# Block 0's first eight expert indices from 8 by 8 sums, and two far V tiles behind unit 2's scores

## What was changed

It reorders four far V tiles on TensorE, moves one copy on ScalarE behind the roots of the first norm, puts the load of the routing keys behind the last far tile, and rewrites the routing of block 0's first four heads: the first eight indices come from the best eight of each half score alone (8 by 8 sums), the other eight afterwards from 16 by 16 sums.

```diff
--- before.py
+++ after.py
@@ -430,6 +430,7 @@
         HALVES = [slice(0, 2 * TB), slice(2 * TB, 4 * TB)]
         WO_BEHIND = list(range(5, V0 + 5, 2))
         WARM = 32
+        FAR = [0, 3, 1, 2]
         NORMS = [("halo", 0), ("mixed", 0), ("halo", 1), ("mixed", 1), ("out", 4), ("mixed", 2), ("out", 5),
                  ("mixed", 3), ("out", 6), ("out", 7)]
         TURNS = [("halo", 0), ("mixed", 0), ("halo", 1), ("mixed", 1), ("chosen", 2), ("mixed", 2), ("chosen", 3),
@@ -500,9 +501,9 @@
             sp.dma_start(wq[:, 0:6], a["pk_wq"][0][:, 0:6]).then_inc(wq0_loaded[0], 16)
             tiles_read(sp, V0 + 4)
             sp.dma_start(wq[:, 6:8], a["pk_wq"][0][:, 6:8]).then_inc(wq0_loaded[1], 16)
-            tiles_read(sp, V0 + 5)
+            sp.dma_start(ln[:, 1:], a["ln_mid"]).then_inc(ln_mid_loaded, 16)
+            sp.wait_ge(v_done, 2 * NT)
             sp.dma_start(keys[:], a["pk_keys"][0]).then_inc(keys_loaded, 16)
-            sp.dma_start(ln[:, 1:], a["ln_mid"]).then_inc(ln_mid_loaded, 16)
             for dst, name in ((cos, "cos_q"), (sin, "sin_q"), (bias, "sw_b"), (sinks, "sw_sinks"),
                               (masks_a, "mask_a"), (masks_b, "mask_b"), (bo, "sw_bo")):
                 sp.dma_start(dst[:], a[name]).then_inc(w1_loaded, 16)
@@ -639,7 +640,7 @@
 
             def project_far(g):
 
-                at, kb = g - V0 - 4, NT - 1
+                at, kb = FAR.index(g - V0 - 4), NT - 1
                 if at == 0:
                     tile_ready(g, kb, True)
                 value_product(g, kb, 0, False)
@@ -735,7 +736,7 @@
             def turn_first(b):
 
                 pe.wait_ge(x0_ready, b + 1)
-                pe.wait_ge(v_out, 2 * NT)
+                pe.wait_ge(v_out, 2 * NT - 1)
                 if b:
                     pe.wait_ge(xt0_out, b)
                 for half in range(2):
@@ -769,6 +770,7 @@
             def half_queries(half):
 
                 pe.wait_ge(xt0_out, 1)
+                pe.wait_ge(v_out, 2 * NT)
                 for c in range(C):
                     pe.wait_ge(wq0_loaded[c // 6], 16)
                     for q, quad in enumerate(QUAD):
@@ -1033,12 +1035,12 @@
             project_near(V0 + 7)
             project_far(V0 + 4)
             values(1)
+            project_far(V0 + 7)
+            turn_out(1)
+            mix_first(1)
+            scores(2)
             project_far(V0 + 5)
             project_far(V0 + 6)
-            turn_out(1)
-            project_far(V0 + 7)
-            mix_first(1)
-            scores(2)
             turn_first(0)
             half_queries(0)
             turn_half_queries(0)
@@ -1353,8 +1355,8 @@
             take(1)
             head_root_first(1)
             copy_out(1)
+            root_first(0)
             take_projected(1, [NT - 1])
-            root_first(0)
             copy_first(0)
             exps(2)
             join_half_queries(0)
@@ -1455,40 +1457,66 @@
                     dve.tensor_tensor(gates[:, b, hh], shifted[:, hh], ginv[:, hh:hh + 1].broadcast_to([P, K]),
                                       ALU.mult).then_inc(gates_ready, 1)
 
+            def look_up_first(eight, width):
+
+                bits = width.bit_length() - 1
+                for half, (op, arg) in enumerate(((ALU.logical_shift_right, bits), (ALU.bitwise_and, width - 1))):
+                    last = own.mark(dve.tensor_scalar(half_u[:, half, eight], poss[:, 0, eight], arg, None, op))
+                own.wait(last)
+                own.link(dve.tensor_copy(rank[:, :, eight], half_u[:, :, eight]))
+                eq = cand[:, 1].rearrange("p a b -> p (a b)")[:, 0:2 * 8 * width].rearrange("p (a b c) -> p a b c", a=2, b=8)
+                own.link(dve.tensor_tensor(eq, rank[:, :, eight].unsqueeze(3).broadcast_to([P, 2, 8, width]),
+                                           iota_rank[:, 0:width].unsqueeze(1).unsqueeze(1).broadcast_to([P, 2, 8, width]),
+                                           ALU.is_equal))
+                own.link(dve.tensor_tensor(eq, eq, idf[:, :, 0, 0:width].unsqueeze(2).broadcast_to([P, 2, 8, width]),
+                                           ALU.mult))
+                own.link(dve.tensor_reduce(eij[:, :, eight], eq, AX.X, ALU.add))
+                own.link(dve.scalar_tensor_tensor(out=eidf[:, eight], in0=eij[:, 0, eight], scalar=float(NK),
+                                                  in1=eij[:, 1, eight], op0=ALU.mult, op1=ALU.add))
+                dve.tensor_scalar(eidx[:, 0, eight], eidf[:, eight], offsets[:, 0:1], None, ALU.add).then_inc(idx_ready, 1)
+
+            def sums_first(into, n):
+
+                own.link(dve.tensor_tensor(into.rearrange("p (a b) -> p a b", a=n),
+                                           top[:, 0, 0, 0:n].unsqueeze(2).broadcast_to([P, n, n]),
+                                           top[:, 1, 0, 0:n].unsqueeze(1).broadcast_to([P, n, n]), ALU.add))
+
             def route_first():
 
-
+                eights = (slice(0, 8), slice(8, 16))
+                values, left = cand[:, 0].rearrange("p a b -> p (a b)"), rest[:, 0].rearrange("p a n -> p (a n)")
+                near = values[:, 0:64]
                 dve.wait_ge(half_sc_out, 1)
-                own.wait(top16([(sc[:, half, 0], top[:, half, 0], idx[:, half, 0], rest[:, 0, half])
-                                for half in range(2)]))
-                own.mark(dve.tensor_copy(idf[:, :, 0], idx[:, :, 0]))
-                own.link(dve.tensor_tensor(cand[:, 0], top[:, 0, 0].unsqueeze(2).broadcast_to([P, K, K]),
-                                           top[:, 1, 0].unsqueeze(1).broadcast_to([P, K, K]), ALU.add))
-                values, left = cand[:, 0].rearrange("p a b -> p (a b)"), rest[:, 0].rearrange("p a n -> p (a n)")
-                for eight in (slice(0, 8), slice(8, 16)):
-                    own.link(dve.max(tops[:, 0, eight], values))
-                    last = own.mark(dve.max_index(poss[:, 0, eight], tops[:, 0, eight], values))
-                    if eight.start == 0:
-                        last = own.mark(dve.match_replace(left, tops[:, 0, eight], values, -3.0e38))
-                    else:
-                        dve.tensor_tensor(shifted[:, 0], tops[:, 0], tops[:, 0, 0:1].broadcast_to([P, K]),
-                                          ALU.subtract).then_inc(exp_in, 1)
-                    own.wait(last)
-                    for half, (op, arg) in enumerate(((ALU.logical_shift_right, 4), (ALU.bitwise_and, K - 1))):
-                        last = own.mark(dve.tensor_scalar(half_u[:, half, eight], poss[:, 0, eight], arg, None, op))
-                    own.wait(last)
-                    own.link(dve.tensor_copy(rank[:, :, eight], half_u[:, :, eight]))
-                    eq = cand[:].rearrange("p a b c -> p (a b c)")[:, K * K:].rearrange("p (a b c) -> p a b c", a=2, b=8)
-                    own.link(dve.tensor_tensor(eq, rank[:, :, eight].unsqueeze(3).broadcast_to([P, 2, 8, K]),
-                                               iota_rank[:].unsqueeze(1).unsqueeze(1).broadcast_to([P, 2, 8, K]),
-                                               ALU.is_equal))
-                    own.link(dve.tensor_tensor(eq, eq, idf[:, :, 0].unsqueeze(2).broadcast_to([P, 2, 8, K]), ALU.mult))
-                    own.link(dve.tensor_reduce(eij[:, :, eight], eq, AX.X, ALU.add))
-                    own.link(dve.scalar_tensor_tensor(out=eidf[:, eight], in0=eij[:, 0, eight], scalar=float(NK),
-                                                      in1=eij[:, 1, eight], op0=ALU.mult, op1=ALU.add))
-                    dve.tensor_scalar(eidx[:, 0, eight], eidf[:, eight], offsets[:, 0:1], None, ALU.add
-                                      ).then_inc(idx_ready, 1)
-                    values = left
+                seen = [own.mark(dve.max(top[:, half, 0, eights[0]], sc[:, half, 0])) for half in range(2)]
+                for half in range(2):
+                    own.wait(seen[half])
+                    last = own.mark(dve.max_index(idx[:, half, 0, eights[0]], top[:, half, 0, eights[0]], sc[:, half, 0]))
+                own.wait(last)
+                own.mark(dve.tensor_copy(idf[:, :, 0, eights[0]], idx[:, :, 0, eights[0]]))
+                sums_first(near, 8)
+                own.link(dve.max(tops[:, 0, eights[0]], near))
+                own.link(dve.max_index(poss[:, 0, eights[0]], tops[:, 0, eights[0]], near))
+                look_up_first(eights[0], 8)
+
+                gone = [own.mark(dve.match_replace(rest[:, 0, half], top[:, half, 0, eights[0]], sc[:, half, 0], -3.0e38))
+                        for half in range(2)]
+                seen = []
+                for half in range(2):
+                    own.wait(gone[half])
+                    seen.append(own.mark(dve.max(top[:, half, 0, eights[1]], rest[:, 0, half])))
+                for half in range(2):
+                    own.wait(seen[half])
```

(11 more changed lines are left out.)

## The program it belongs to

```python
def peer(x, w_query, sub_keys, u_emb, v_emb):        # for one block of tokens
    q = (xb @ w_query).reshape(Tb, PK_HEADS, 2, PK_KEY_DIM // 2)
    sc = jnp.einsum('thcd,hcnd->thcn', q, sub_keys)
    s1, i1 = lax.top_k(sc[:, :, 0], K)               # K = 16
    s2, i2 = lax.top_k(sc[:, :, 1], K)
    cand = (s1[..., :, None] + s2[..., None, :]).reshape(Tb, PK_HEADS, K * K)
    cidx = (i1[..., :, None] * PK_N_KEYS + i2[..., None, :]).reshape(Tb, PK_HEADS, K * K)
    top_s, pos = lax.top_k(cand, K)
    eidx = jnp.take_along_axis(cidx, pos, axis=-1)
    g = jax.nn.softmax(top_s, axis=-1)
    hval = jax.nn.gelu(jnp.einsum('thkd,td->thk', u_emb[eidx], xb), approximate=False)
    return jnp.einsum('thk,thkd->td', g * hval, v_emb[eidx])

for i in range(DEPTH):
    mix = diff_attention(...) if i % 2 == 0 else swa_attention(...)
    x = layer_norm(DN_ALPHA * x + mix, ln1_g[i], ln1_b[i])
    x = layer_norm(DN_ALPHA * x + peer(x, ...), ln2_g[i], ln2_b[i])
```

## Baseline

| | before |
|---|---|
| median of 3 runs | 994.27 us |
| profiled execution, its own time | 996.38 us |
| its span, slowest core (cores 977.3 to 994.6) | 994.6 us |
| busy: DVE, PE, ACT, POOL | 639.4, 567.0, 448.7, 297.9 us |
| queue of the ring's gathers | 251.68 MB, 75.4% of 16 engines' span |
| chain that ended last: DMA ring | 33% of the span |
| far tiles V0+5 and V0+6 on PE | 132.77 to 135.35 us |
| routing keys, 512 KB: issued, time to landing | 134.43 us, 6.2 us |
| weight tiles of 512 KB, median time to landing | 4.9 us |
| granted clock 140 to 144, 144 to 148, 148 to 152 us | 1.00, 0.57, 1.00 |
| DMA share 152 to 160, 160 to 164, 176 to 180 us | 0.02 or less, 0.88, 0.99 |

### Its profile

One profiled execution on the slowest core, in us unless ns is written; L12 is line 12 of the kernel. 1 busy time (PEld: TensorE's weight loads), 2 busy tenths in 40 slices (PEclk: granted clock), 3 DMA queues, 4 the chain that ended last, 5 costly groups with the idle time before them and its releaser, 6 DMA issues.

```text
span 994.6 us, 15392 instructions; the slowest of 8 cores (977.3 to 994.6 us)
## 1 busy us (share of the span) xinstructions
PE 567.0 (57%) x5546; PEld 283.9 (29%) x5546; DVE 639.4 (64%) x1740; ACT 448.7 (45%) x1121; POOL 297.9 (30%) x263
## 2 busy tenths in 40 slices
PE   8999983664555455425555643673558357633333
PEld 7788851221221121202322300330223023300000
DVE  3675227766875876555765579667775898696334
ACT  3775335555663555544333443453343455552122
POOL 0000002343443332422132353433243334434430
PEclk9999996595776575757666855685656657855555
DMA  8566535999999999999999799999999998899995
GB/s 223 180 198 195 181 121 157 341 342 334 327 337 341 339 327 342 300 321 335 319 331 331 250 286 344 337 342 334 331 333 326 331 344 294 278 308 330 339 342 203
DMA packets 49772, 295.30 MB, mean 297 GB/s; under 512 B 8216, under 2 KB 9760, under 8 KB 18720
## 3 DMA queue, kind: packets, MB, share of 16 engines
q0 software_dynamic: 36864, 251.68, 75.4%
q1 hardware_dynamic: 12832, 42.63, 13.8%
HBM read 310.54 MB, written 0.52 MB: 313 GB/s over the span
## 4 chain that ended last, share of the span: by engine, by line
DMA 35%; PE 26%; DVE 17%; ACT 11%; issue 8%; another core or an unknown queue 1%; POOL 1%; SPq 0%; POOLq 0%; DVEq 0%; ACTq 0%
DMA ring<-in_pk_uv,ew_eidx 33%; PE accA L835 7%; DVE ring L1512 5%; PE cb L715 2%; DMA da_w<-in_da_w 2%; ACT ew_gelu L1242 2%; ACT ew_xrep L1232 2%; DVE accB L1512 1%; PE cb L978 1%; PE cb L993 1%; ACT ew_diag L1246 1%; ACT L1242 1%; POOL ring L574 1%; PE accA L612 1%
## 5 line engine op out<-in xcount | busy, mean ns | idle before, releaser
L574 POOL DMA_INDIRECT ring<-in_pk_uv,ew_eidx x256 | 297.1, 1161 | 674.2 <-PE accA L835 456.6
L835 PE MATMUL accA<-ring,ew_diag 128*32 128x256 f32 x2048 | 236.6, 554 | 343.1 <-ACT ew_diag L1246 340.3
L1512 DVE SCALAR_TENSOR_TENSOR ring<-ring,ew_xrep 128x1024 f32<-128x1024 f32 x192 | 232.8, 1224 | 155.3 <-DMA ring<-in_pk_uv,ew_eidx 154.0
L1242 ACT ACTIVATE ew_gelu<-sel,ew_h 128x32 f32<-128x32 f32 x256 | 81.8, 320 | 329.4 <-DVE ring L1512 247.0
L835 PEld LDWEIGHTS accA<-ring,ew_diag 128*32 128x32 f32 x2048 | 54.2, 131 | 495.5 <-ACT ew_diag L1246 443.2
L1512 DVE SCALAR_TENSOR_TENSOR accB<-ring,ew_xrep 128x1024 f32<-128x1024 f32 x64 | 78.8, 1232 | 39.4 <-DMA ring<-in_pk_uv,ew_eidx 37.2
L1246 ACT ACTIVATE ew_diag<-ew_gelu,ew_gates 128x32 f32<-128x32 f32 x256 | 82.3, 322 | 9.2
L1232 ACT ACTIVATE ew_xrep<-ew_x 32x256 f32<-32x256 f32 x128 | 52.9, 414 | 3.5 <-DVE ew_x L1649 1.8
L1520 DVE TENSOR_TENSOR da_whl<-da_w,da_whl 128x1024 fp32r<-128x1024 f32 x24 | 29.3, 1222 | 25.3 <-ACT da_whl L1070 25.1
L1242 ACT ACT_TABLE_LOAD x32 | 41.1, 1283 | 0.6
L1070 ACT ACTIVATE da_whl<-da_w 128x1024 fp32r<-128x1024 f32 x24 | 25.5, 1062 | 25.3 <-DMA da_w<-in_da_w 24.8
(11 more groups left out here) (255 smaller groups left out, 1029.9 us busy)
## 6 DMA issues: line engine op xcount, KB each, us to landing
da_w<-in_da_w SPq DMA_DIRECT2D x24, 512.0 KB, 4.9
ew_sw_w<-in_sw_w SPq DMA_DIRECT2D x8, 640.0 KB
da_wo<-in_da_w_o SPq DMA_DIRECT2D x8, 512.0 KB, 6.2
ring<-in_pk_uv,ew_eidx POOLq DMA_INDIRECT x256
ew_wo<-in_sw_w_o SPq DMA_DIRECT2D x8, 512.0 KB
ew_wq<-in_pk_wq SPq DMA_DIRECT2D x8, 512.0 KB
ew_wq<-in_pk_wq SPq DMA_DIRECT2D x1, 3072.0 KB, 12.3
da_x_stage<-in_x_t SPq DMA_DIRECT2D x4, 512.0 KB, 10.2
```

The costliest lines, as they stand in the source:

```text
L574: pool.indirect_dma_start(out=ring[s % RING], out_offset=None, in_=a["pk_uv"], in_offset=bass.IndirectOffsetOnAxis(ap=eidx[:, m % 2, k:k + ...
L835: pe.matmul(accA[quad, m % 2, 0:W], diag[:, s % 4], ring[s % RING][:, D:][:, cols], start=(k == 0), stop=(k == STEPS - 1)).then_inc(pv_don ...
L1242: act.activation(spread[:, s % 4], sel[:], ACT.Gelu, scale=h[:, m % 2, at]).then_inc(gelu_done, 1)
L1512: dve.scalar_tensor_tensor(out=u_times_x, in0=u, scalar=1.0, in1=xrep[:, b], op0=ALU.mult, op1=ALU.mult, accum_out=h[:, b, k:k + 1]).then_ ...
```

## Measured

The kernel needs nearly the same time, 0.44% less.

The changed kernel takes 989.9 us (median of 22 runs, 986.1 to 1000.09) against 994.11 us for the kernel before (22 runs beside them); the ratio is 0.9956, 95% interval 0.9941 to 0.9972. It is faster by 4.2 us, and 990.3 us was forecast. All ratios here leave out the few runs in which one die of the chip ran over 1% slower than usual at a lower clock, and are not the quotients of the medians printed beside them.

The account below looks back on a forecast made before the run. From about 160 us the kernel was taken as bound by its gathers, so block 0's first indices count: 1.3 + 0.6 + 2.9 = 4.8 us earlier, less a fifth, 4 us, giving 990.3 us, range 987.0 to 993.5.

Parts of the forecast that it names:

- The tiles moved away from the front of the output product: Two last V tiles ahead of turn_out(1) replaced by one far tile: output product starts at 135.8 instead of 137.16, 1.3 us earlier.
- The gap of TensorE ahead of the routing queries filled: Tiles fill TensorE's gap before turn_first, where the clock fell: could give 1.5 us, counted 0.6 after exps(2) and keys.
- The shorter routing chain: First maximum to index: two match_replaces, two maxima, two searches fewer (1.5 us), six operations halved or quartered; in sum 2.9 us.
- In sum 4.8 us forecast: Block 0's first index comes 1.3 + 0.6 + 2.9 = 4.8 us earlier.
- The work queued for the DMA engines when the seventh gather comes: Seventh gather moves only about 2 us; the backlog of about 5 us shrinks by 3 and does not run dry.
- A fifth taken off for later waits: Of the 4.8 us at the index, a fifth is lost to later waits, leaving 4 us, 990.3.
- The strongest way to slower: Earlier gathers lengthen ScalarE's and VectorE's stall until 166.5 by 6 us, ring empties, about 997 us; chance of slower 0.06.

## Afterwards

### Why the prediction was right

The forecast was 990.3 us (987.0 to 993.5), the kernel took 989.9 us. Main cause, shown: once the gathers run, the DMA engines are full for some 380 us (a share of 0.96 or more in every 20 us up to 540 us, on the slowest core) and set the pace, so the time falls by nearly as much as block 0's first gather starts sooner. It starts 5.4 us sooner (17.9 instead of 23.3 us after the head norm of unit 1, mean of the cores), the 32nd gather 5.1 us, the 65th 5.7 us, and the kernel takes 4.2 us less. With GpSimd made to wait for the second eight indices, and all else as changed, the first gather came at 23.7 us, the 32nd and the 65th within 0.1 us of before, and the kernel took 996.03 us against 996.64 us, 0.9989 of before (0.9960 to 1.0018): the gain was gone.

Point by point:

- **The tiles moved away from the front of the output product: forecast 1.3 us, measured 1.7.** Two of the last V tiles (132.70 to 135.74 us on core 3 of the kernel before) were taken out from in front of the attention's output product. The copy of block 0's transposed tokens starts 7.86 us after the head norm instead of 9.58 us. The mechanism was right, the term too small: transpose, copy and start of the product were put at about 1.3 us from the end of the norm, and they take 1.22 us from its start (2.95 us before).
- **The gap of TensorE ahead of the routing queries filled: forecast 0.6 us, measured 0.9.** On core 3 of the kernel before, a granted clock of 0.57 had made the 64 matmuls of the queries take 3.52 us instead of 1.95 us. Twelve spare products in that gap, in the kernel before, brought them to 1.95 us and the first gather 0.9 us forward. The forecast held back too much for the routing keys: it let them be issued at 141.4 us and land at 146.3 to 147.6 us, by loads of before that took 4.9 to 6.2 us, but after the change they land 3.6 to 4.1 us after their issue at 142.6 us, and their product starts 0.46 us after its other input, as before. What does hold the rest of the 1.6 us is ScalarE, as the forecast said: it is in the exponentials of unit 2 until about 146.3 us, while the queries are done at 145.7.
- **The shorter routing chain: forecast 2.9 us, measured 2.8.** It takes 3.64 us from first maximum to index instead of 6.46. The steps that the forecast named come to some 2.5 us only (1.5 us for two replacements, two maxima and two searches, and 1.0 us for three operations of 256 elements cut to 64 and three cut to 128). What makes up the 2.9 us, and the 2.8 measured, is a third replacement, of 0.41 us on 256 sums, which it did not name. It stood ahead of the index before and stands behind it now. The estimate of 0.14 us for each 128 elements held: 256, 128 and 64 elements took 0.42, 0.29 and 0.22 us. The Trainium skill (VectorE: DVE Perf Modes, section on the TRN2 errata) states (N + 151) / 0.96 ns for a float32 addition of two tensors, and that it was found exact at 512 and 2048 elements. Worked out with it, the estimate for 256, 128 and 64 elements is 0.42, 0.29 and 0.22 us, and the trace agrees. Quartering an operation, from 256 to 64 elements, thus only halved its time.
- **In sum 4.8 us forecast, 5.4 measured at the first gather.** The misses of the three terms, 0.4 and 0.3 us too low and 0.1 us too high, are the difference.
- **The work queued for the DMA engines when the seventh gather comes: forecast to shrink by 3 us and not to run dry; it shrank by about 2.** The seventh gather waits for the first weighted sum, which frees its buffer. It was to move by about 2 us and moved by 3.5 (39.3 to 35.8), and most of that comes with the order: with only the V tiles, ScalarE's copy and the keys' load moved, it came 3.0 us sooner, with only the routing rewritten 0.7 us. The DMA share of the slowest core stayed at 0.95 or above from 156 to 180 us. At the 13th gather the lead is 4.4 us again and at the 65th 5.7.
- **A fifth taken off for later waits: 4.0 us forecast, 4.2 measured.** The number came out, the reason is not shown, and in part this is luck: the term had no row behind it. Up to the 161st gather the lead over before is 5.6 us (540.6 instead of 546.2), but from the 97th on about 1 us of it seems to belong to the one profile of before, since the kernel with its first gather held back, which stands within 0.3 us of before from the 13th to the 65th, is 1.0 us ahead at the 161st as well. At the end of the span the lead is 4.1 us in this profile and 5.7 in a second one of the same kernel (849.1 and 847.4 instead of 853.2). Single profiles scatter by that much there: with only the order changed, the end came 3.1 and 6.1 us sooner in two profiles. In this profile 1.6 us of the lead go between the 209th and the 225th gather, in the second 0.7; on the slowest core that stretch runs from 825 to 876 us, where the DMA share falls to 0.76, which fits a gain given back to later waits and does not prove it. How much of a single median is chance stays open too: the ratios of two comparisons of the whole change were 0.9956 and 0.9947.
- **The strongest way to slower did not come.** It was that the stall of ScalarE and VectorE once the gathers run (5.2 and 4.2 us before, on the slowest core) would grow. On cores 0 to 3 it shrank: VectorE idled 4.0 to 4.8 us there before and idles 2.3 to 2.6 us now. On cores 4 to 7 it was 2.4 to 2.6 us and is 2.5 to 3.6.

The two parts add up to the 65th gather: there the new order alone is worth 3.0 us, the new routing alone 2.2, both 5.7. Further on this is not shown: at the 161st each alone is 4.5 to 4.8 us ahead of the one profile of before, and both together 5.6 and 6.1 in two profiles. As times, the order alone measured 0.9928 of before on one chip and 0.9986 on another, the routing alone 0.9964; the division is taken from the traces, not from these. On TensorE's clock, the Trainium skill (TensorE: Matmul & The Clock Gate, section "What's actually happening") states that a clock gate runs the array at 2.4 or 1.2 GHz by how busy it has been of late. In the kernel before, the trace agrees for seven cores, where the clock granted after the gap of 3.2 us was the lower one of the two for most of the queries (64 matmuls in 3.06 to 3.64 us). On the eighth, after a gap of the same length, it stayed at the full one (1.95 us).

### What to carry to other kernels

Where a long stage is bound by its DMA, find the instruction that starts the first transfer and count everything ahead of it on its chain at nearly full price (here 4.2 us of time for 5.4 us at the first gather), and nothing that happens beside it. Move work that the chain does not need (here the last tiles of V, the second eight indices) behind it, best into an idle stretch of the same engine just ahead of a burst of matmuls, where it also keeps the clock up. A consumer that falls behind at first costs little as long as the queue stays full (with only the routing rewritten, a lead of 2.6 us was 0.7 at the seventh gather and 2.2 at the 32nd): look at the DMA share of that stretch, and at a gather some ten places later, before counting the wait as a loss.

### What the runs showed that was not expected

The two dies differ at the start of the gathers. In the kernel before, ScalarE and VectorE of cores 0 to 3 idle until about 9 us after the first gather, often with a releaser that the profile does not show ("remote"), those of core 4 until 5.4 and 7.4 us after it. On core 1 of the kernel with the order alone:

```profile
163.45 0.37 ACT L1118 ACTIVATE da_sq<-cb,da_rinv 128x128 f32<-128x128 f32 x1 [5.12 <-remote]
163.60 0.50 DVE L1545 TENSOR_TENSOR cb<-cb,da_after 128x320 f32<-128x320 f32 x1 [4.16 <-remote]
```

There the seventh gather comes 16.2 to 16.6 us after the first on cores 0 to 3 and 14.6 to 15.1 us on cores 4 to 7, in both executions. In the changed kernel this difference is nearly gone: 17.4 to 17.9 us on cores 0 to 3 and 17.6 to 18.7 on the others, and 17.4 to 18.4 and 17.6 to 17.9 in its second profile. The new routing is not what removes it by itself: in the changed kernel with the first gather held back it is there again, with 13.2 to 16.2 us on cores 0 to 3 and 11.9 to 12.1 on the others. What the two engines wait for was not tried and stays open. At the 13th gather, counted from the first, the two dies no longer differ with the order alone (30.9 to 32.8 and 30.3 to 32.4 us), so the stall cost no time that these runs can show.
